# A fused two-block kernel: three PSUM places for the folded Fourier projection, its transforms in one run, and other orders at the ends of the FFNs

**Trace summary.** The page is one execution under the profiler, slowest core; times in us unless marked ns, Lnnn a source line. Parts: engine busy times, 40 slices in busy tenths (PEclk is TensorE's granted clock), DMA queues, the critical chain, the costliest instruction groups (busy, mean ns, idle before and its releaser), DMA issues.

```text
span 1734.5 us, 30873 instructions
## 1 busy us (share of the span) xinstructions
PE 1692.5 (98%) x12480; PEld 1499.5 (86%) x12480; DVE 1105.7 (64%) x1748; ACT 685.0 (39%) x887; POOL 4.6 (0%) x12
## 2 busy tenths in 40 slices
PE   9999999999889999999999999999999999999998
PEld 7999888887788999998888888988889899989997
DVE  7787847544388777674464464942256756678887
ACT  5444546324244444432222122522246434454443
POOL 0000000000000000000000000000000000000000
PEclk9999999999999999999999999999999988999999
DMA  7455466265824554422222222232222344444541
GB/s 274 176 187 190 179 256 237 112 255 213 313 100 175 192 181 182 170 97 97 97 97 97 97 95 99 98 122 97 101 73 104 122 170 168 176 153 184 193 173 70
DMA packets 37794, 267.51 MB, mean 154 GB/s; under 512 B 4252, under 2 KB 4508, under 8 KB 5712
## 3 DMA queue, kind: packets, MB, share of 16 engines
q1 hardware_dynamic: 37008, 263.42, 41.4%
q0 software_dynamic: 704, 2.89, 0.5%
HBM read 265.25 MB, written 1.05 MB: 154 GB/s over the span
## 4 chain that ended last, share of the span: by engine, by line
PE 54%; DVE 2%; ACT 1%; issue 1%; DMA 0%; DVEq 0%; ACTq 0%
PE PS L383 12%; PE PS L384 12%; PE PS L389 12%; PE PS L568 5%; PE PS L570 2%; PE PS L711 2%; PE PS L712 2%; PE PS L713 2%; PE PS L1222 2%; PE PS L1270 1%; PE PS L1209 1%; ACT W_HI L365 1%; DVE W_LO L377 1%; PE PS L471 0%; DVE NT L1758 0%
## 5 line engine op out<-in xcount | busy, mean ns | idle before, releaser
L377 DVE TENSOR_TENSOR W_LO<-RAW,W_HI 128x2048 fp32r<-128x2048 f32 x211 | 478.5, 2268 | 153.5 <-ACT W_HI L365 152.8
L365 ACT ACTIVATE W_HI<-RAW 128x2048 fp32r<-128x2048 f32 x209 | 399.0, 1910 | 360.8 <-PE PS L389 236.4
L383 PE MATMUL PS<-HS,W_HI 128*128 128x256 f32 (+1 forms) x1104 | 356.8, 326 | 2.7 <-ACT SGG L1676 1.8
L568 PE MATMUL PS<-HS,W_HI 128*128 128x512 f32 x1008 | 357.8, 399 | 0.8 <-DVE W_LO L377 0.8
L384 PE MATMUL PS<-HS,W_LO 128*128 128x256 f32 (+1 forms) x1104 | 350.8, 321 | 0.0
L389 PE MATMUL PS<-HS,W_HI 128*128 128x256 f32 (+1 forms) x1024 | 331.2, 323 | 0.0
L570 PE MATMUL PS<-HS,W_LO 128*128 128x256 f32 x1008 | 283.2, 281 | 0.0
L383 PEld LDWEIGHTS PS<-HS,W_HI 128*128 128x128 f32 x1104 | 210.9, 191 | 35.8 <-issue 18.8
L568 PEld LDWEIGHTS PS<-HS,W_HI 128*128 128x128 f32 x1008 | 189.5, 188 | 46.6 <-DVE W_LO L377 1.0
L383 PE MATMUL PS<-HID_HI,W_HI 128*128 128x256 f32 (+1 forms) x720 | 221.2, 307 | 3.5 <-DVE HID_LO L1817 3.5
L384 PEld LDWEIGHTS PS<-HS,W_LO 128*128 128x128 f32 x1104 | 211.1, 191 | 15.0
(11 more groups left out here) (378 smaller groups left out, 2076.5 us busy)
## 6 DMA issues: line engine op xcount, KB each, us to landing
RAW<-stream SPq DMA_DIRECT2D x249, 1024.0 KB, 4.8
XC<-xin SPq DMA_DIRECT2D x2, 512.0 KB, 4.7
XC<-xin POOLq DMA_DIRECT2D x1, 1024.0 KB, 9.8
out<-NT SPq DMA_DIRECT2D x4, 256.0 KB, 2.2
CON<-consts POOLq DMA_DIRECT2D x1, 548.0 KB, 6.0
LW<-lora POOLq DMA_DIRECT2D x1, 512.0 KB, 6.6
DFT<-dft POOLq DMA_DIRECT2D x1, 266.0 KB, 2.8
ROPE<-rope POOLq DMA_DIRECT2D x1, 256.0 KB, 2.8
```

The source lines that it names most:

```text
L365: nc.scalar.activation(W_HI[s % RING][:], RAW[u % RING][:], ACT.Copy).then_inc(hi_done, 1)
L377: last = nc.vector.tensor_tensor(W_LO[s % RING][:, o], RAW[u % RING][:, o], W_HI[s % RING][:, o].bitcast(F32), ALU.subtract)
L383: nc.tensor.matmul(acc, w_hi, x_hi, start=first, stop=False)
L568: nc.tensor.matmul(BK8[2 * (t % 2) + w][:].rearrange("p (a n) -> p a n", a=2), W_HI[sl][:, c:c + P], HS[:, :, 0, k], start=(k == 0), stop= ...
```

**Starting point.**

| measure | value |
|---|---|
| time, median of 3 runs | 1734.14 us |
| lowest and highest run | 1729.33 and 1737.59 us |
| the profiled execution's own time | 1736.25 us |
| span of the profile | 1734.5 us |
| TensorE busy | 1692.5 us (98%), 12480 matmuls |
| VectorE busy | 1105.7 us (64%) |
| ScalarE busy | 685.0 us (39%) |
| mean share of the DMA engines, queue 1 | 41.4% |
| granted TensorE clock, mean of the span | 0.987 |

**Task.**

```python
def swiglu(h, w1, w3, w2):
    return (jax.nn.silu(h @ w1) * (h @ w3)) @ w2
...
def fourier_branch(f, p_four):
    B, L, _ = f.shape
    fg = f.reshape(B, L, FOURIER_GROUPS, FOURIER_DG).astype(jnp.float32)
    mixed = jnp.fft.fft2(fg, axes=(1, 3), norm="ortho").real
    return mixed.reshape(B, L, FOURIER_W).astype(f.dtype) @ p_four

def merge(r, fo, ga, gf, w_out):
    return (jax.nn.sigmoid(ga) * r + jax.nn.sigmoid(gf) * fo) @ w_out
```

**Modification.**

- Fourier projection: its tiles use three places in PSUM (banks 4, 5, 6 for the even half and 0, 1, 7 for the odd half) and three buffers each for YE and YO. The retention projection beside it has two banks where it had four. The next gate projection waits for six tiles of OF ahead of its first use of banks 6 and 7.
- Transforms: the eight products into ZZ run one after the other. Of the two gate units that stood between them, one now follows them, and the other stands between the second and the third group of the next transform.
- Ends of the FFNs: the last pair of iterations is taken out of the loop. The last hidden tile writes its high part straight from the product, and the first four tiles of the down projection take their high passes once that is there and their low passes after. Where the FFN has only the tokens, the gate of that tile is summed ahead of a weight split on VectorE, and its up half goes in three passes of 256 columns in place of one of 512 and one of 256, so that ScalarE has no copy to make for it.
- The load of ScalarE's square root table moves ahead of the last weight split of each FFN.
- Set-up memsets count on one semaphore in place of four.

```diff
@@ -290,8 +290,8 @@
         X_HI, X_LO = XS[:, 0], XS[:, 1]
         EDGE = sb("EDGE", [4, DM], A0 + 8256)
         XE = sb("XE", [4, EVEN], A0 + 12352)
-        YE = sb("YE", [P, 2, EVEN], A0 + 13312)
-        YO = sb("YO", [P, 2, ODD + 1], A0 + 14400)
+        YE = sb("YE", [P, 3, EVEN], A0 + 12896)
+        YO = sb("YO", [P, 3, ODD + 1], A0 + 14464)
         WSUM = sb("WSUM", [P, 2, UNIT], D0)
...
             return BK8[(5, 6, 4, 5, 6, 4, 6, 4)[m]][:, 0:ROWS]
+
+        FOUR_BANK = ((4, 5, 6), (0, 1, 7))
...
                     tt = f * FT + t
-                    apart = halves == 2 and j is None
+                    apart = halves == 2 and t < 2
                     if tt >= 2 and not apart:
...
                                              H_HI[:, 0, k], H_LO[:, 0, k], k == 0, k == KT - 1)
-                            elif halves == 1:
+                            elif halves == 1 and (t < FT - 1 or w == 0):
                                 nc.tensor.matmul(BK8[2 * (t % 2) + w][:].rearrange("p (a n) -> p a n", a=2), W_HI[sl][:, c:c + P], HS[:, :, 0, k],
...
@@ -579,21 +581,31 @@
                     sl = s % RING
 
                     early = 4 if i == 10 else 0
-                    for m, t in ([(m, 0) for m in range(early)] + [(m, 1) for m in range(early)] +
-                                 [(m, t) for m in range(early, KT) for t in range(2)]):
+
+                    def passes(m, t, low):
+
+                        c = (t * KT + m) * P
+                        acc = BK8[4 + m % 4][:, 0:n]
+                        if low:
+                            return nc.tensor.matmul(acc, W_HI[sl][:, c:c + P], HID_LO[:, t, 0:n], start=False, stop=(t == 1))
+                        return two(acc, W_HI[sl][:, c:c + P], W_LO[sl][:, c:c + P], HID_HI[:, t, 0:n], t == 0)
+
+                    for m, t, part in ([(m, 0, None) for m in range(early)] + [(m, 1, False) for m in range(early)] + [(m, 1, True) for m in range(early)] +
+                                       [(m, t, None) for m in range(early, KT) for t in range(2)]):
                         if m == 0 and (t == 0 or early):
 
                             a = f * FT + 2 * i + 1 + (t if early else 1)
-                            pe.wait_ge(S("hid_lo"), a if j is None else (j - j0) * 2 + a)
+                            pe.wait_ge(S("hid_hi" if part is False else "hid_lo"), a if j is None else (j - j0) * 2 + a)
                         d = f * 88 + i * 8 + m
                         if t == 0 and d >= 4:
 
                             pe.wait_ge(S("down_added"), d - 3 if j is None else (j - j0) * 8 + d - 3)
-                        c = (t * KT + m) * P
-                        last = three(BK8[4 + m % 4][:, 0:n], W_HI[sl][:, c:c + P], W_LO[sl][:, c:c + P],
-                                     HID_HI[:, t, 0:n], HID_LO[:, t, 0:n], t == 0, t == 1)
-                        if t == 1:
-                            last.then_inc(psum_ready, 1)
+                        if part is not True:
+                            passes(m, t, False)
+                        if part is not False:
+                            last = passes(m, t, True)
+                            if t == 1:
...
@@ -602,12 +614,12 @@
                     wait_unit(s)
                     sl = s % RING
                     d = f * 88 + 80
-                    for q, t in ([(q, 0) for q in range(4)] + [(q, 1) for q in range(4)] +
-                                 [(q, t) for q in range(4, 16) for t in range(2)]):
+                    for q, t, part in ([(q, 0, None) for q in range(4)] + [(q, 1, False) for q in range(4)] + [(q, 1, True) for q in range(4)] +
+                                       [(q, t, None) for q in range(4, 16) for t in range(2)]):
                         h, m = q // 8, q % 8
                         if q < 4:
                             if q == 0:
-                                pe.wait_ge(S("hid_lo"), f * FT + FT - 1 + t)
+                                pe.wait_ge(S("hid_hi" if part is False else "hid_lo"), f * FT + FT - 1 + t)
                             if t == 0:
                                 pe.wait_ge(S("down_added"), d + q - 3)
                         elif t == 0 and q < 12:
...
                             pe.wait_ge(S("down_added"), d + q - 11)
                         c = (t * KT + m) * P
-                        last = three(BK8[4 + q % 4][:, 0:ROWS], W_HI[sl][:, c:c + P], W_LO[sl][:, c:c + P],
-                                     HID_HI[:, t, h * ROWS:(h + 1) * ROWS], HID_LO[:, t, h * ROWS:(h + 1) * ROWS], t == 0, t == 1)
+                        acc, rows_ = BK8[4 + q % 4][:, 0:ROWS], slice(h * ROWS, (h + 1) * ROWS)
+                        if part is not True:
+                            two(acc, W_HI[sl][:, c:c + P], W_LO[sl][:, c:c + P], HID_HI[:, t, rows_], t == 0)
+                        if part is False:
+                            continue
...
+                    pe.wait_ge(S("set_up"), 4)
                     up_ctx(0)
                     up_ctx(1, (0,))
                     norm_spread("nd")
                     up_ctx(1, (1,))
                 up(0, s0)
                 up(1, s0 + 1)
-                with pe.Fori(1, 11) as j:
+                with pe.Fori(1, 10) as j:
                     up(2, s0 + 2, j, 1)
                     down(0, s0 + 3, j, 1)
                     up(3, s0 + 4, j, 1)
+                up(20, s0 + 29)
+                down(9, s0 + 30)
+                up(21, s0 + 31)
                 if halves == 2:
                     down_last(s0 + 32)
                 else:
...
@@ -1240,9 +1259,10 @@
                     last = nc.tensor.matmul(BK8[6 + q % 2][:, 0:BOTH], FX[q // 4][k][:, q % 4 * P:(q % 4 + 1) * P], DFT[:, k, 0:BOTH],
                                             start=(k == 0), stop=(k == 1))
                 last.then_inc(S("zz"), 1)
-                if q in (1, 3):
-                    beside(10 + q // 2)
+            beside(10)
             for g in range(4):
+                if g == 2:
+                    beside(11)
                 pe.wait_ge(S("zz_out"), 2 * g + 2)
                 if g >= 2:
                     pe.wait_ge(S("xm_out"), g - 1)
@@ -1261,10 +1281,10 @@
                 sl = s % RING
                 for w in range(2):
                     m = 2 * FOLD[s] + w
-                    if m >= 2:
-                        pe.wait_ge(S("of_out"), m - 1)
+                    if m >= 3:
+                        pe.wait_ge(S("of_out"), m - 2)
                     for half, (o, n) in enumerate(((0, EVEN), (EVEN, ODD))):
-                        bank = BK8[(4, 0)[half] + w]
+                        bank = BK8[FOUR_BANK[half][m % 3]]
                         for g in range(4):
                             c = ((half * 2 + w) * 4 + g) * P
...
                     last.then_inc(psum_ready, 1)
 
-            cols("ret_proj", [2, 3, 6, 7], lambda k: R_HI[:, k], lambda k: R_LO[:, k], ROWS, "or_out", kt=16, tiles=1,
+            cols("ret_proj", [2, 3], lambda k: R_HI[:, k], lambda k: R_LO[:, k], ROWS, "or_out", kt=16, tiles=1,
                  first=("r_split", 0))
             pe.wait_ge(S("dft_in"), 32)
             pe.wait_ge(S("xm_out"), 5)
             four(PHASE["four0"])
             four(PHASE["four0"] + 1)
-            cols("ret_proj2", [2, 3, 6, 7], lambda k: R_HI[:, k], lambda k: R_LO[:, k], ROWS, "or_out", kt=16, tiles=1, tile0=4)
+            cols("ret_proj2", [2, 3], lambda k: R_HI[:, k], lambda k: R_LO[:, k], ROWS, "or_out", kt=16, tiles=1, tile0=4)
             four(PHASE["four1"])
             four(PHASE["four1"] + 1)
             pe.wait_ge(S("or_out"), 8)
+            pe.wait_ge(S("of_out"), 6)
             cols("gates2", [2, 3, 6, 7], xh, xl, ROWS, "gate2_out")
             pe.wait_ge(S("of_out"), 8)
             cols("out2", [4, 5, 0, 1], lambda k: M2_HI[:, k], lambda k: M2_LO[:, k], ROWS, "x_out2", first=("m2_split", 0),
...
                     act.wait_ge(psum_ready, mark if j is None else (j - j0) * 12 + mark)
                     if halves == 1:
-                        gs = (0, 1, 1, 2)[f] * FT + t + 1
+                        gs = (0, 1, 1, 2)[f] * (2 * FT - 1) + 2 * t + 1
                         A(SILU[:, t % 2, ROWS:512], BK8[2 * (t % 2)][:, ROWS:512], ACT.Copy).then_inc(S("low_out"), 1)
-                        act.wait_ge(psum_ready, mark + 1 if j is None else (j - j0) * 12 + mark + 1)
-                        A(PROD[:, t % 2, ROWS:512], BK8[2 * (t % 2) + 1][:, ROWS:512], ACT.Copy).then_inc(S("low_out"), 1)
-                        act.wait_ge(S("low_sum"), 2 * gs - 1 if j is None else (j - j0) * 4 + 2 * gs - 1)
+                        if t < FT - 1:
+                            act.wait_ge(psum_ready, mark + 1 if j is None else (j - j0) * 12 + mark + 1)
+                            A(PROD[:, t % 2, ROWS:512], BK8[2 * (t % 2) + 1][:, ROWS:512], ACT.Copy).then_inc(S("low_out"), 1)
+                        act.wait_ge(S("low_sum"), gs if j is None else (j - j0) * 4 + gs)
```

(91 more changed lines are left out.)

**Estimate beforehand.** TensorE, busy for 98% of the span, was taken to bound the kernel. Terms 11.5 + 3 + 1.5 - 0.5 = 15.5 us off 1734.1 gave near 1719 us; predicted 1720 us, range 1711 to 1732 us.

**After the run.** The edit hardly moved the run time (-0.43%).

| | kernel before | kernel after |
|---|---|---|
| median | 1734.17 us (20 runs) | 1726.49 us (20 runs) |
| lowest and highest | 1725.22 and 1741.30 us | 1721.91 and 1732.52 us |
| span of the profiled execution | 1734.5 us | 1721.5 us |
| mean granted clock in it | 0.987 | 0.992 |

The ratio is 0.9957, with a 95% interval from 0.9944 to 0.9971: the kernel became 7.7 us faster by the medians. The two profiled executions lie 13.0 us apart.

The account below looks back on a forecast made before the run.

Parts of the forecast that it names:

- The wait for OF: Fourier projection: TensorE waited twice for OF to free a PSUM pair; a third place would give back 1.7 us.
- The clock: Fourier projection: granted clock of 0.83, 0.92 and 0.76 in three stretches loses 9.8 us; expected to stay up without the wait.
- The doubt that the narrow tiles bring the clock down by themselves: Fourier projection: narrow tiles may lower the clock, wait or no wait; then 6 to 8 us saved, about 1727 us.
- the most likely outcome by the prediction: Whole kernel: faster by over 0.5%, chance 0.66; within 0.5% had 0.28, slower by over 0.5% had 0.06.
- The ends of the FFNs: FFN ends: 3 us of the 3.5 us of HID_LO waits saved, and perhaps 1.5 us from waits for sums of squares.
- The waits for the sums of squares: After the FFNs: earlier square root table and residual adds shorten these 5.0 us of waits by perhaps 1.5 us.
- The transforms in one run: Transforms: the 1.5 us wait on a gate unit falls on the transforms instead and grows by about 0.5 us.
- The feared collapse of the clock on this stretch: Transforms: the new order opens waits of several us that bring down a full-speed clock, about 1744 us.

**Why the prediction was right in direction and too high in size.**

**The main cause of the measured gain** is the Fourier projection. TensorE waited there twice for 0.8 us until VectorE had added a tile out of PSUM, and such a gap among these tiles (products of 128 to 260 columns, which the prediction called narrow) can bring the granted clock from 2.4 to 1.2 GHz for 3 to 10 us. Three PSUM places remove the gap. With them alone the kernel took 1726.55 us against 1735.36 us for the kernel before measured along with it (ratio 0.9937, 0.9916 to 0.9958). With the whole change in place but the old wait put back, it took 1732.25 us. The stretch from the last transform to the last projected tile took 66.1 us in both traces without the wait; in the five traces with it, it took 76.4, 71.0, 73.1, 72.7 and 71.8 us, a mean of 73.0 us. The difference is 6.9 us: 1.7 us of waiting, and the remaining 5.2 us go with the clock.

**The wait for OF (1.7 us expected back): right.** It is gone after the change, and the four tiles around the first of the two waits come 2.4 to 2.5 us apart.

**The clock (9.8 us expected back): right mechanism, wrong size. This is the step that failed.** The prediction took the loss in one profiled execution as what every execution pays. It was a bad one: both waits were followed by about 5 us lost. The other four traces with the wait lost 3.4, 6.4, 5.2 and 5.2 us in the same 60 us, so the mean of the five is 6.0 us (more than the 5.2 us above, since these 60 us reach past the last tile, and since a Fourier tile at half clock takes 4.35 us against 2.42 us, 1.8 times its time and not twice). Of ten waits in them seven were followed by a fall. The mean clock recorded with the executions points the same way without any trace. Take (1 - mean clock) x span as the time lost to the clock (some 4 us of it lie at the very end, where TensorE has nothing to do). Over 49 executions of the kernel before it is 19.8 us (standard error 0.7), over 20 of the kernel after 15.5 us (0.8). The clock gave back 4.3 us (1.1), not 9.8 us. The rest of the time, which is the measured time less that loss, went from a mean of 1714.8 us (0.2) to 1710.8 us (0.4), which is 4.0 us. With the old wait put back into the kernel after, 12 executions lost 19.9 us (1.0) to the clock with a rest of 1713.0 us (0.4): putting the wait back took 4.4 us by the clock and 2.2 us by the rest. The two groups of executions of the kernel before, 20.8 and 18.6 us, show how far such a mean moves by itself.

**The doubt that the narrow tiles bring the clock down by themselves: refuted, although its time came true.** If the tiles kept the clock low with or without the wait, the prediction said, 6 to 8 us would be saved and the time be about 1727 us. 1726.49 us was measured, and that agreement is luck: the clock did rise to 1.00 in the projection, only the loss before had been put too high. The forecast itself, 1720 us, was 6.5 us too low, and the most likely outcome by the prediction, more than 0.5% faster, did not come: it was 0.43%. Neither trace without the wait has a fall in the projection, and neither has the one in which extra products filled the wait while the two PSUM places stayed: there the stretch took 67.9 us with the clock at 1.00. Putting the old wait back into the kernel after, with its three places, brought the falls back (0.91 and 0.77 in two stretches of 20 us). In all, seven of the ten places with the gap had a fall, and none of the six without it. Nor does every gap bring the clock down: three of the ten did not, and TensorE waits 0.7 and 1.5 us between 1356 and 1361 us in the kernel before, 0.7 and 2.0 us between 1354 and 1359 us in the kernel after, with the clock at 1.00 in both. Whether the narrow tiles have a part in it was not varied. That a tile at half clock is fully "busy" (the stretch at 0.50 that gave rise to the doubt) does not say that it keeps the clock low: with the old wait put back the clock fell at 1416.5 us and rose at 1419.6 us, while the Fourier tiles ran on to 1421.2 us. The Trainium skill, "TensorE: Matmul & The Clock Gate", section "A second HAM failure mode: psum-queue depth-cycling", describes TensorE idling briefly between groups of matmuls while it cycles through PSUM banks, with the clock moving between its two levels; these traces agree, with gaps of 0.8 us. The Trainium skill, "TensorE: Matmul & The Clock Gate", section "What's actually happening", says that the chip's observation of activity does not start anew with the kernel, and that the point of a change of clock therefore varies. That falls came after 7 of 10 like waits agrees, though no run here varied that phase by itself.

**The ends of the FFNs (3 us and 1.5 us expected): the first half right, the second not seen.** Making the high part first removed all four waits for the low part, 3.5 us, and left 0.8 us of new ones for the residual adds, so 2.7 us. The waits for the sums of squares should have shrunk by 1.5 us, and no such gain is seen: 5.0 + 1.0 us before (on VectorE and on ScalarE), 4.7 + 1.6 us after. They vary by more than that, as a second trace of the kernel before had 6.3 + 2.4 us, so a gain of 1.5 us may be hidden. With this part alone the time without the clock's share was 1712.7 us against 1714.8 us: 2.1 us for the whole part where 4.5 us had been expected. Its measured ratio, 0.9962 (0.9940 to 0.9985), is a larger gain, but its 9 executions also lost 2.7 us less to the clock than those of the kernel before measured along with them (18.1 us, standard error 1.4, against 20.8 us, 0.9).

**The transforms in one run (0.5 us of cost expected): right by the wait.** The wait of 1.5 us for a gate activation became one of 2.0 us for the first copied transform. In both orders ScalarE is then at a weight split of 1.9 us and a table load of 1.3 us, behind which the gate and the transform stand. With this part alone the kernel took 1734.26 us against 1733.83 us for the kernel before (ratio 1.0007, 0.9988 to 1.0026). The feared collapse of the clock on this stretch did not come: it is 1.00 there.

**What stays open.** The single parts add to 0.94% (0.63 + 0.38 - 0.07), and the whole gave 0.43%. Without the clock's share they agree better: 1.6 us for the three places, 2.1 us for the FFN ends, -1.0 us for the transforms, together 2.7 us against 4.0 us for the whole, which is within the error of such a sum (over 1 us). Most of the surplus lies in the clock, whose falls elsewhere in the kernel (around the norms and in the first mixer) also vary from execution to execution. Whether the third place lowers them too, or whether the 6 executions with the places alone and the 9 with the FFN ends alone happened to be good ones, was not settled. Nor was the kernel with its two places and the wait filled by extra products: its projection stretch was 5.1 us shorter than the mean with the wait, while its time was only 1.4 us below the kernel before (from 4.5 us below to 1.7 us above) and its executions lost only 1.7 us less to the clock. So the filled wait shows the cause in the trace of the stretch, not in the time of the kernel. What makes the clock fall after one wait and not after the next stays open too.

**What to carry to other kernels.**

A short wait of TensorE can be worth more than its own length, because the clock may fall after it for 3 to 10 us: look at the granted clock in windows of a few us around it, and if a tile waits for PSUM, give the stage one more place. Before a clock loss goes into a sum, weigh it by how often it happens: a second trace of the same program and the mean clock of all its executions cost little, and one trace overstated the loss here about twofold. Waits removed on TensorE's own path came back nearly in full (1.6 of 1.7 us for the places, 2.1 of 2.7 us for the FFN ends); a function table loaded earlier gave nothing that could be seen in the sum of the waits behind it.

**What the runs showed of the hardware that was not expected.**

The clock falls after identical waits in some executions only, seven times in ten in the traces with the wait. The falls come in steps: every isolated one cost about 1.7, 3.4 or 5.1 us of full-speed time. A gap of 2.0 us ahead of products of 258 columns did not bring the clock down in the trace of the kernel after, and gaps of 0.8 us between products of 128 and 260 columns did. With two products of 256 columns that nobody reads in each gap (1.08 us of TensorE) the clock stayed up at both places of the one trace taken.

The clock also falls without a gap. In the trace of the kernel before TensorE is busy from 226 to 249 us without a break, and 32 products of 8 columns each lie in that time, their starts 0.1 us apart; soon after them the clock is at half for 3.4 us. These are the products, and then the windows of 5 us around them:

```profile
244.72 1.85 PE L772 MATMUL PS<-CON,SQQ 128*128 128x8 f32 x16
246.42 1.93 PE L772 MATMUL PS<-CON,SQK 128*128 128x8 f32 x16
...
245.00:250.00 5.00, 5.00 (x42) 5.00 (x42) 0.99 (x3) 2.28 (x4) 0.00 (x0) 0.91 0.49 190
250.00:255.00 5.00, 5.00 (x35) 5.00 (x34) 2.77 (x2) 2.95 (x5) 0.00 (x0) 0.75 0.19 54
```

Five of the eight traces have such a fall at this place (the kernel before twice, the kernel after, the three places alone, the old wait put back), and three have none. So very narrow products may do here what the prediction feared of the Fourier tiles; no run varied them.
